# Projections of a hybrid attention layer with each rotary column computed once, in 8 tiles of 128 columns

## The edit

1. Columns: the rotary columns of each head are projected once. A head is split into rows 0-15 (rotary), 16-31 and 32-63, and eight heads give four tiles: one rotary, one of the rows 16-31 of all heads, two of the rows 32-63 of four heads each. Both projections go from 10 to 8 tiles.
2. Way to the heads: ScalarE copies a whole tile from PSUM to a `stage` buffer, and SyncE sends its rows to the heads (40 transfers after the rotary tile of q in `np`; 64 in `na`, of which 40 directly behind the last scores of head group 0). The unrotated rotary rows of q go to rows 64-79 of each head, so that the compressed scores read the same tile; the mask rows move to 96-127, and rows 64-95 are zeroed by VectorE after its rotations.
3. Steps of `na`: the four compressed steps of the first unit no longer stand ahead of everything, the others and the mask transposes are placed anew, and the 48 fills are dealt anew over the steps.
4. PSUM in `na`: score banks in two pairs with one exponential of up to 1024 columns a step (before: three single banks, one exponential of 512), and one fill bank (before: two). A finished fill and its copy now stand ahead of the step's scores and exponential.

```diff
+def _eight_heads(base):
+
+    heads = [base + 64 * h for h in range(8)]
+    middle = [b + 16 + i for b in heads for i in range(16)]
+    upper = [b + 32 + i for b in heads for i in range(32)]
+    return _rotary(heads), middle, upper[:128], upper[128:]
...
+    q, k = _eight_heads(OFF["q_df"]), _eight_heads(OFF["k_df"])
+    cols = [c for part in (0, 1, 2, 3) for which in (q, k) for c in which[part]]
...
-TILES = [("c", 0), ("c", 1), ("k", 0), ("k", 1), ("r", 1), ("r", 0)] + [("q", j) for j in range(4)]
-WN_TILE = [2, 3, 8, 9, 1, 0, 4, 5, 6, 7]
+TILES = [("c", 0), ("c", 1), ("p", 0), ("p", 1), ("r", 1), ("r", 0), ("p", 2), ("p", 3)]
...
         n0, more = len(out), i + 1 < len(units)
-        after = CMP_AFTER[bool(u[2])] if more else []
+        after = CMP_AFTER[min(u[2], 2)] if i and more else []
         for j, (hh, last, segs) in enumerate(base):
-            add(segs, unit=u, unit_starts=j == 0 and u[2] > 0)
+            if i == 0 and j in FIRST_OWN:
+                cmp_step(u, FIRST_OWN.index(j))
+            needs = u[2] > 0 and hh == 0 and any(x[0] == "sel" and x[9] for x in segs)
+            add(segs, unit=u, unit_starts=needs)
             if j in after:
                 cmp_step(units[i + 1], after.index(j))
+            if i == 0 and j in FIRST_NEXT:
+                cmp_step(units[1], FIRST_NEXT.index(j))
         if more and units[i + 1][2]:
-            out[n0 + (12, 21, 18)[min(u[2], 2)]]["selT"] = units[i + 1]
+            out[n0 + (18 if i == 0 else (14, 24, 27)[min(u[2], 2)])]["selT"] = units[i + 1]
     for n, st in enumerate(out):
         st["key"] = (s, n)
 
     def pieces(m):
-        if m < 3:
+        if m < 10 or 28 <= m < 36:
             return (4, 4)
-        if m < 16:
-            return (2, 2, 2, 2)
-        return (2, 1, 2, 1, 2) if m < 24 else (3, 3, 2) if m % 2 else (2, 2, 2, 2)
+        if m < 24:
+            return (2, 2, 2, 2) if m < 16 else (2, 1, 2, 1, 2)
+        return (2, 1, 1, 1, 1, 2) if m < 28 else (1,) * 8
 
     n = 0
-    for m in range(56):
-        if m == 24:
+    for m in range(48):
+        if m == 28:
             n = next(k for k, st in enumerate(out) if st.get("unit") == units[4])
...
+CMP_AFTER = [[0, 2, 4, 6], [4, 7, 10, 13], [4, 8, 12, 16]]
+FIRST_OWN = [0, 1, 5, 9]
+FIRST_NEXT = [1, 3, 6, 7]
...
+    def np_stage(s, n):
+
+        kind, j, tg, u = units_of(s)[n]
+        if tg == 0 and u >= 6:
+            act.wait_ge(*at(("put_k", "put_m")[j - 2], s))
+        to = stage[j % 2] if kind == "p" else stage[3 - j]
+        act.wait_ge(*at("proj", (s, n)))
+        act.copy(out=to[:, tg * 512:(tg + 1) * 512], in_=pb(np_bank(s, n))).then_inc(*tick("un_a", (s, n)))
...
+            dve.memset(KE[g][64:96, :], 0.0)
+        for h in range(8):
+            dve.memset(Tq[h][96:128, 0:512], 0.0)
+            ze = dve.memset(Tq[h][64:96, :], 0.0)
+        ze.then_inc(*tick("zeros", s))
...
+        sp.wait_ge(*at("un_v", last(5)))
+        sp.wait_ge(*at("zeros", s))
+        for h in range(8):
+            for r in range(2):
+                i = 64 * r + 8 * h
+                sp.dma_start(out=Tq[h][8 * r:8 * r + 8, :], in_=Rr[0][i:i + 8, :]).then_inc(*land("roped", (s, h, r)))
+                sp.dma_start(out=Tq[h][64 + 8 * r:72 + 8 * r, :], in_=stage[3][i:i + 8, :]).then_inc(
+                    *land("roped", (s, h, r, "plain")))
+        for u in (6, 7):
+            sp.wait_ge(*at("un_a", last(u)))
+            for a in range(4):
+                sp.dma_start(out=Tq[4 * (u - 6) + a][32:64, :], in_=stage[u - 6][32 * a:32 * a + 32, :]).then_inc(
+                    *land("roped", (s, u, a)))
+        sp.wait_ge(*at("roped", (s, 7, 3)))
+        sp.wait_ge(*at("put_k", s))
+        sp.wait_ge(*at("put_m", s))
...
+            if n >= 2:
+                pe.wait_ge(*at("nexp", (s, n - 2)))
             for kind, g, Q, hh, kb, c0, c1, off, mask, opens, closes in st["segs"]:
-                bank = parts[n][off // 512][0]
-                if off % 512 == 0:
-                    q = given.index((n, off // 512))
-                    if q >= 3:
-                        pe.wait_ge(*at("nexp", (s, *given[q - 3])))
+                bank = 2 * (n % 2) + off // 512
                 h = g * 4 + hh
                 if kind == "cmp":
-                    left, right = (kcmpH if h % 2 else kcmpL)[g][:, :], QU[h // 2][:, Q * 512:Q * 512 + 512]
+                    left, right = kcmp[g][:, :], Tq[h][0:96, Q * 512:Q * 512 + 512]
+                elif kind == "win":
+                    left = KW[g][0:64, kb * 128:(kb + 1) * 128]
+                    right = Tq[h][0:64, Q * 512 + c0:Q * 512 + c1]
                 else:
-                    left = (KW if kind == "win" else KE)[g][0:96, kb * 128:(kb + 1) * 128]
-                    right = Tq[h][0:96, Q * 512 + c0:Q * 512 + c1]
+                    left = KE[g][:, kb * 128:(kb + 1) * 128]
+                    right = Tq[h][:, Q * 512 + c0:Q * 512 + c1]
                 mm = pe.matmul(pb(bank)[:, off % 512:off % 512 + c1 - c0], lhsT=left, rhs=right, start=True,
                                stop=True)
-                if off % 512 + c1 - c0 == parts[n][off // 512][1]:
-                    mm.then_inc(*tick("nqk", (s, n, off // 512)))
+            mm.then_inc(*tick("nqk", (s, n)))
...
-            if k0 == 0 and m > 1:
-                pe.wait_ge(*at("dun_a", (s, m - 2)))
+            if k0 == 0 and m > 0:
+                pe.wait_ge(*at("dun_a", (s, m - 1)))
...
-            for i, (bank, w) in enumerate(nsa_parts(steps)[n]):
-                act.wait_ge(*at("nqk", (s, n, i)))
-                if n >= NPT and i == 0:
-                    act.wait_ge(*at("npv", (s, n - NPT)))
-                act.activation(out=PT[n % NPT][:, 512 * i:512 * i + w], in_=pb(bank)[:, 0:w], func=AF.Exp,
-                               scale=0.125).then_inc(*tick("nexp", (s, n, i)))
+            b, w = 2 * (n % 2), st["width"]
             if st["fill"] and st["fill"][2] == 8:
                 dp_copy(s, st["fill"][0])
+            act.wait_ge(*at("nqk", (s, n)))
+            if n >= NPT:
+                act.wait_ge(*at("npv", (s, n - NPT)))
+            act.activation(out=PT[n % NPT][:, 0:w], in_=ps[:, b:b + 2, :].rearrange("p b q -> p (b q)")[:, 0:w], func=AF.Exp,
+                           scale=0.125).then_inc(*tick("nexp", (s, n)))
...
+        def put_back(u):
+
+            to, which, part = (QD, KD)[u % 2], u % 2, u // 2
+            sp.wait_ge(*at("dun_v" if u < 2 else "dun_a", (s, NTT + 4 * u + 3)))
+            for j in range(4):
+                for c in range(2):
+                    if part == 0:
+                        for r in range(2):
+                            a, b = 64 * c + 8 * r, 64 * r + 8 * (2 * j + c)
+                            sp.dma_start(out=to[a:a + 8, j, :], in_=dRr[which][b:b + 8, :]).then_inc(
+                                *land("droped", (s, u, j, c, r)))
+                    elif part == 1:
+                        a, b = 64 * c + 16, 16 * (2 * j + c)
+                        sp.dma_start(out=to[a:a + 16, j, :], in_=stage[2 + which][b:b + 16, :]).then_inc(
+                            *land(f"dput{which}", (s, u) if (j, c) == (3, 1) else (s, u, j, c)))
+                    elif j // 2 == part - 2:
+                        a, b = 64 * c + 32, 32 * (2 * (j % 2) + c)
+                        sp.dma_start(out=to[a:a + 32, j, :], in_=stage[2 + which][b:b + 32, :]).then_inc(
+                            *land(f"dput{which}", (s, u) if (j % 2, c) == (1, 1) else (s, u, j, c)))
+
+        steps = nsa_steps(s)
+        sp.wait_ge(*at("nqk", (s, max(n for n, st in enumerate(steps) if any(x[1] == 0 for x in st["segs"])))))
+        for u in range(3):
+            put_back(u)
+        turn_y((s, 1, 0), 0)
+        put_back(3)
+        turn_y((s, 1, 0), 1)
+        put_back(4)
+        for u, (Q, pair) in ((None, (1, 0)), (5, (1, 1)), (None, (2, 0)), (6, (2, 1)), (None, (3, 0)), (7, (3, 1))):
+            if u is not None:
+                put_back(u)
+            turn_y((s, 1, Q), pair)
         sp.wait_ge(*at("droped", (s, 1, 3, 1, 1)))
+        for which in range(2):
+            sp.wait_ge(*at(f"dput{which}", (s, 6 + which)))
+        sp.drain().then_inc(*tick("dready", s))
...
+            if tg == 0 and u >= 4:
+                act.wait_ge(*at(f"dput{u % 2}", (s, u - 2)))
+            act.copy(out=stage[2 + u % 2][:, tg * 512:(tg + 1) * 512], in_=pb(7)).then_inc(*tick("dun_a", (s, m)))
```

More of the change, by code:

```diff
@@ L56, in prep_shared @@
     out = {}
[L57 to L60, removed]
+    cols = list(range(OFF["k_c"], OFF["k_c"] + 128)) + list(range(OFF["v_c"], OFF["v_c"] + 128))
+    ks, kw = [OFF["k_s"], OFF["k_s"] + 64], [OFF["k_w"], OFF["k_w"] + 64]
+    cols += [b + 32 + i for b in kw for i in range(32)] + [b + 16 + i for b in ks + kw for i in range(16)]
+    turned, middle, low, high = _eight_heads(OFF["q_nsa"])
+    cols += middle
+    for r in range(2):
```

(127 more changed lines are left out.)

75 lines of the change are left out of this document (24 added, 51 removed).

## The computation

```python
proj = x @ w_in
q_nsa, k_c, v_c, k_s, v_s, k_w, v_w, g_nsa, q_df, k_df, v_df, g_merge = split(proj)

def rope_partial(t, pos):            # half = 8
    r1, r2, rest = t[..., :8], t[..., 8:16], t[..., 16:]
    return concat([r1 * cos - r2 * sin, r1 * sin + r2 * cos, rest])

q_rot = rope_partial(q_nsa)
k_cmp, v_cmp = compress_blocks(k_c, ...), compress_blocks(v_c, ...)   # 127 blocks
o_cmp, probs = compressed_attention(q_nsa, k_cmp, v_cmp)              # q without rotation
idx = select_blocks(probs, S)                                         # top 8 blocks of 64
o_slc = selected_attention(q_rot, rope_partial(k_s), v_s, idx)
o_win = window_attention(q_rot, rope_partial(k_w), v_w)               # last 512 keys
y_a = g0 * o_cmp + g1 * o_slc + g2 * o_win
y_b = diff_attention(rope_partial(q_df), rope_partial(k_df), v_df, ...)
merged = gm0 * (y_a @ w_branch_a) + gm1 * (y_b @ w_branch_b)
h = layer_norm(alpha * x + merged @ w_o)
out = layer_norm(alpha * h + swiglu(h))
```

## Where the time went without the edit

| quantity | before |
|---|---|
| median of 3 runs | 2527.68 us (2522.6 to 2538.76) |
| the profiled execution | 2521.69 us, its span 2520.1 us on the slowest core |
| spans of the 8 cores | 2508.3 to 2520.1 us, granted clock 0.981 to 0.986 |
| busy: PE, PEld, DVE, ACT, POOL | 2336.6, 1188.9, 1250.4, 1163.4, 756.6 us |
| chain that ended last | PE 76%, DVE 12%, issue 6%, ACT 3% |
| exponentials of the sparse stage (L1062) | 912, 475.2 us busy, mean 605 ns, idle before them 109.4 us |
| score matmuls from KE (L969) | 640, 193.9 us busy |
| differential projection fills (L1032) | 576, 178.9 us busy |
| first and last sparse exponential, both sequences | 135.1 and 1685.0 us |
| first differential exponential | 451.1 us |

### One profiled run, no edit

One profiled execution on the slowest core, in us unless ns is written; L12 is line 12 of the kernel. 1 busy time (PEld: TensorE's weight loads), 2 busy tenths in 40 slices (PEclk: granted clock), 3 DMA queues, 4 the chain that ended last, 5 costly groups with the idle time before them and its releaser, 6 DMA issues.

```text
span 2520.1 us, 48465 instructions; the slowest of 8 cores (2508.3 to 2520.1 us)
## 1 busy us (share of the span) xinstructions
PE 2336.6 (93%) x15620; PEld 1188.9 (47%) x15904; DVE 1250.4 (50%) x2680; ACT 1163.4 (46%) x1913; POOL 756.6 (30%) x1445
## 2 busy tenths in 40 slices
PE   6978899899999999999998888999999999999997
PEld 3545455555444444444445444555554444444443
DVE  4855552465587222212786565525566961122137
ACT  4268789888224210011424786988861241101112
POOL 1034443443125200010841444434331351001027
PEclk9999899999999999999999998999999999999999
DMA  9510221611525721152982002224114246202402
GB/s 222 77 18 10 31 32 22 95 21 26 125 35 122 136 40 18 17 80 32 261 167 42 10 10 37 33 43 73 25 39 108 59 109 105 37 6 38 76 17 117
DMA packets 155571, 162.06 MB, mean 64 GB/s; under 512 B 100928, under 2 KB 106560, under 8 KB 154816
## 3 DMA queue, kind: packets, MB, share of 16 engines
q0 software_dynamic: 51328, 74.30, 19.9%
q1 hardware_dynamic: 104000, 84.64, 13.2%
HBM read 191.76 MB, written 16.78 MB: 83 GB/s over the span
## 4 chain that ended last, share of the span: by engine, by line
PE 76%; DVE 12%; issue 6%; ACT 3%; DMA 1%; POOL 1%; DVEq 0%; ACTq 0%; POOLq 0%; SPq 0%
PE ps L1766 12%; PE ps L1741 12%; PE ps L1746 12%; PE ps L969 7%; PE ps L597 5%; PE ps L1032 4%; PE ps L1304 4%; PE ps L993 4%; PE ps L1319 3%; PE ps L1647 3%; PE ps L1286 2%; PE ps L1024 2%; PE ps L1513 2%; PE ps L1505 2%; PE ps L705 1%
## 5 line engine op out<-in xcount | busy, mean ns | idle before, releaser
L1062 ACT ACTIVATE PT<-ps 128x512 bf16<-128x512 f32 (+1 forms) x912 | 475.2, 605 | 109.4 <-PE ps L969 100.5
L1777 ACT ACTIVATE sgt<-ps 128x512 bf16<-128x512 f32 x176 | 105.1, 597 | 652.5 <-PE ps L1741 652.5
L1798 DVE TENSOR_TENSOR AT<-ps,sgt 128x512 bf16<-128x512 f32 x176 | 121.6, 691 | 456.7 <-PE ps L1746 452.9
L1741 PE MATMUL ps<-h1T,wgub 128*128 128x512 bf16 x1380 | 333.5, 382 | 12.0 <-DMA h1T<-hbf 10.1
L1746 PE MATMUL ps<-h1T,wgub 128*128 128x512 bf16 x1380 | 332.5, 381 | 1.5
L1766 PE MATMUL ps<-WDN,AT 128*128 128x512 bf16 x1380 | 303.1, 379 | 1.5
L1349 ACT ACTIVATE DT<-ps 128x1024 bf16<-128x1024 f32 (+1 forms) x288 | 267.1, 977 | 70.3 <-PE ps L1286 70.3
L1090 POOL TENSOR_SCALAR_AFFINE_SELECT PT<-PT 128x128 bf16<-128x128 bf16 x512 | 148.5, 314 | 311.2 <-ACT PT L1062 309.8
L1741 PEld LDWEIGHTS ps<-h1T,wgub 128*128 128x128 bf16 x1408 | 138.1, 98 | 179.9 <-issue 16.5
L1746 PEld LDWEIGHTS ps<-h1T,wgub 128*128 128x128 bf16 x1408 | 138.4, 98 | 168.7 <-issue 5.0
L1766 PEld LDWEIGHTS ps<-WDN,AT 128*128 128x128 bf16 x1408 | 137.8, 98 | 166.1
(11 more groups left out here) (184 smaller groups left out, 3128.2 us busy)
## 6 DMA issues: line engine op xcount, KB each, us to landing
wgub<-wgu POOLq DMA_DIRECT2D x44, 512.0 KB, 5.3
z2acc<-x SPq DMA_DIRECT2D x32, 512.0 KB, 9.0
out<-z2acc SPq DMA_DIRECT2D x32, 512.0 KB, 2.8
mwbuf<-wgm POOLq DMA_DIRECT2D x48, 256.0 KB, 4.8
WDN<-wdn POOLq DMA_DIRECT2D x44, 256.0 KB, 13.6
xs<-x SPq DMA_DIRECT2D x16, 512.0 KB, 20.3
xf<-x SPq DMA_DIRECT2D x16, 512.0 KB, 5.1
wbuf<-wn POOLq DMA_DIRECT2D x20, 256.0 KB, 9.7
```

What stands on the lines that cost most here:

```text
L1062: act.activation(out=PT[n % NPT][:, 512 * i:512 * i + w], in_=pb(bank)[:, 0:w], func=AF.Exp, scale=0.125).then_inc(*tick("nexp", (s, n, i)))
L1741: mm = pe.matmul(pb(b), lhsT=wgub[j % 3][:, k, 0:128], rhs=h1T[:, k, cs], start=k == 0, stop=k == 7)
```

## A guess before measuring

TensorE was taken to bound the kernel (93% busy), with other engines also setting the pace where the change acts. Terms -14 - 7 + 10 + 1.5 = -9.5 us a sequence, -19 us in all, gave 2508 us, range 2470 to 2538.

## On the chip

Change in run time: +2.0%.

| quantity | after |
|---|---|
| median of 4 runs | 2576.03 us (2574.92 to 2576.96) |
| ratio to the kernel before | 1.0205, 95% interval 1.0175 to 1.0234 |
| the profiled execution | 2575.79 us, its span 2574.2 us on the slowest core |
| spans of the 8 cores, granted clock | 2563.6 to 2574.2 us, 0.964 to 0.969 |
| exponentials of the sparse stage | 496, 441.2 us busy |

A forecast was written before the change was run, and what follows sets the result against it.

The forecast's parts named there:

- Dropping 64 matmuls a stage saves 14 us each.: Projection and sparse stages: 64 matmuls at 0.23 us, about 14 us each, 56 us in all; first projection stage returns none.
- an earlier start of the fills of 3 us: Projection tail: zero fills start some 3 us earlier, without the memsets ahead of them.
- The copy that reuses the stage buffer stalls 10 us.: Sparse stage, group boundary: 40 queued transfers take 27 us, the copy comes about 17 us on; stall of 10 us.
- The 27 us for 40 transfers: Sparse stage, group boundary: SyncE issues 40 transfers at 0.62 us plus 2 us, which the differential rows wait for.
- The tail grows by 1 to 2 us.: After the rotations: fills, transfers and landing take 49 us against 44.6, starting 3 us earlier: +1 to +2 us a sequence.
- ten fills of 1.76 us and eight short ones at 21 us: Projection tail: VectorE's zero fills of 32 x 2048 plus eight of 512 columns take about 21 us before SyncE's transfers.
- 14 + 7 us come back in the sparse stage.: Sparse stage: 14 us from dropped matmuls plus 7 us from interleaving compressed steps, gained in each sequence.
- The 7 us for the interleaved steps: Sparse stage, first units: interleaving the compressed steps may return 7 of the 15 us TensorE is idle there.
- The 14 us for the matmuls: Sparse stage: 64 fewer matmuls at 0.23 us each save about 14 us a sequence.
- Strongest way to the slower side: the paired banks, 2544 us.: Sparse stage: bank coupling costs 0.15 us a step, 72 us over two sequences, less 56 saved; slower overall had chance 0.16.

## Looking back

### Why the prediction was wrong

The main cause of the slowdown (+2.05%, 1.0175 to 1.0234) is that work taken off TensorE came back as serial waits on short instructions outside it: behind one copy of ScalarE in each sparse stage (22.7 and 21.9 us), in each tail of the projections (+11.7 and +12.2 us), and once at the start (+11.2 us). With the transfers that the copy wants sent first, the wait for the zero fills split by head, and the old order of the transposes of x, the same smaller projections took 2498 us and not 2576, 0.990 of the time before.

- *"Dropping 64 matmuls a stage saves 14 us each."* The matmuls went, all 256. For the projection stage I expected nothing of it back, since VectorE's rotations and what follows set the pace, with an earlier start of the fills of 3 us. That was half right. In the first sequence the last rotation ended 1.1 us earlier (88.6 us against 89.7, with the old order of the transposes of x), in the second 7.1 us (53.7 against 60.8 us from its first projection). The longer tail ate it; with the three waits undone or shortened, the second sequence's whole projection stage is 6 us shorter than before (100.9 against 106.9 us) and the first's 1 us longer (136.2 against 135.1).
- *"The copy that reuses the stage buffer stalls 10 us."* The mechanism was right, the size was half: 22.7 us. The 27 us for 40 transfers held (26.5 of issue, and 1.7 until the last had landed). The two ends were off: SyncE did not start at the last scores (about 320.9 us) but 8.3 us later, since a transpose of the finished head group stands ahead in its program; and the copy was ready 13.9 us behind the scores, not 17. 8.3 + 26.5 + 1.7 - 13.9 is 22.6 us. Sending the wanted 8 transfers first removed all of it, and the kernel took 2534 us, 1.6% less. The Trainium skill, "DMA: Bandwidth & Descriptors", section "Issuing engines are not separate DMA queues", says that issuing from several engines only saves the time of initiating on a sequencer and calls that usually small beside the transfer. For one transfer the trace agrees: 0.6 us of issue, 2.3 us from its start to the landing. For 40 in a row it does not carry: 26.5 us of issue and 1.7 us behind it. No run here issued them from two engines.
- *"The tail grows by 1 to 2 us."* It grew by 12 us. The steps that I added up, fills and then 40 transfers, were the right ones and did follow each other; the fills were priced too low. I priced ten fills of 1.76 us and eight short ones at 21 us; they took 27.3 us (100.9 to 128.2), because VectorE loses 0.46 us ahead of each long fill, visible in the trace of before ahead of the same kind of memset and not counted. So it was 27.3 + 26.9 + 1.7 = 56 us behind the rotations, not 49. And I set the earlier start of 3 us against it, which is no part of the tail. With the wait for the fills split by head and nothing else changed, the tail fell from 57.1 and 58.3 to 47.6 us and the kernel took 2554 us; with all three waits undone the kernel took 2498 us, and with the fills on GpSimd as well the tails fell to 33.3 and 40.2 us and the kernel took 2472 and 2477 us.
- The Trainium skill, "VectorE: DVE Perf Modes", section "Zero memsets can be issued as uint32 (trn2)", says that a memset takes one cycle per element whatever its type, so zeros in bf16 are better written as half as many words. The trace of before agrees that the type does not matter: 256 columns of float32 took 0.27 us and 512 of bf16 0.48 us. By that page a fill would take about 0.9 us, an estimate (half of 1.76); no run here tried it. Whether it would shorten the tail as GpSimd did is open.
- *Not in the prediction at all: the transposes of x.* Their new order was in the diff, four short lines in two functions, and I did not ask which ScalarE cast each one waits for. It cost 12.3 us of the first sequence, by the end of the last rotation with and without it (100.9 and 88.6 us); with the old order alone the kernel took 2566.2 and 2569.8 us, 6 to 10 us less.
- *"14 + 7 us come back in the sparse stage."* With the stall gone the stage is 9 to 10 us shorter, not 21. The 7 us for the interleaved steps were too low: with the old order put back, the stages were 9.4 and 8.1 us longer (medians over the cores). The 14 us for the matmuls are what failed. With the old order, the removed matmuls shortened nothing (medians of 315.2 and 313.5 us against 314.7 and 315.2 before). I counted TensorE's busy time there as time on the path and charged nothing in the sum for the paired banks, the single fill bank and the new deal of the fills. Whether the matmuls were off the path or these changes cost as much was not separated. Four of these microseconds are at the stage's end (6.2 us from last to first exponential, 2.3 before), most of them TensorE's wait of 3.3 us for SyncE's drain.
- *"Strongest way to the slower side: the paired banks, 2544 us."* The kernel did get slower, but not by this: without the three waits the same paired banks run at 2498 us. The whole rearrangement of the stage without the new step order cost 12 to 15 us a sequence, where this estimate had 36 us for the banks; what they cost beside the other parts stays open.

### What to carry to other kernels

When matmuls are traded for small transfers, count the transfers as instructions of one in-order engine: number times 0.67 us here, from the moment that engine is free, to the moment the consumer needs the last byte, and put first in its program what is wanted first. A wait for all of a set of buffers, where each transfer needs one, turns two 27 us jobs into 54 us; a tick for each buffer took 10 us off. Moving work on one engine ahead helps only if what feeds it is moved too: for each reordered instruction name the engine that releases it and where that one stands in its own order.

### What the runs showed of the hardware

- SyncE issued a transfer of 8 rows of 4 KB in 0.62 us, one about every 0.67 us, whatever the source (rotated rows or `stage`), and 8 of 32 rows in 5.0 us.
- A zero fill of 32 x 2048 bf16 took 1.76 us on VectorE and 1.80 us on GpSimd: for this operation GpSimd is about as fast, and it was idle there. Fills on VectorE followed each other only every 2.86 us (with a short one of 0.48 us between).
- The window with most of the 22.7 us stall had a granted clock of 0.70 and the next one 0.84, between the two levels of 1.2 and 2.4 GHz; with the stall gone they had 0.89 and 1.00, and the mean clock of the cores rose from 0.966 to 0.974. In time the lower clock cost next to nothing beyond the stall: without stalls of 22.7 and 21.9 us the two sparse stages were 22.9 and 22.1 us shorter.
